# ScalarE copies turned probabilities before its exponentials, weight splits behind them are bunched into the short steps, latent keys are made in a row, reciprocals move ahead of a scaling

## What was changed

- `turned(step)` stands ahead of ScalarE's exponentials in the forgetting attention too, where it stood behind them and behind what goes beside.
- The quarters of a weight chunk that ScalarE splits beside an attention go into other steps: in the forgetting attention quarter 0, then 1 and 2, then 3 in three steps in a row instead of one in each of four; in the latent attention two, one, none and one.
- The eight latent products before the attention get another order and other banks: key pair 3 comes right behind key pair 2, its sums, roots and VectorE multiplications all come before the attention, and the waits of TensorE fit this. The roots of the last four query heads are taken in step 5 instead of 3.
- VectorE takes the reciprocal for the step before ahead of the multiplication of the maxima with the query roots (latent attention) and of what stands beside.

```diff
@@ -285,9 +285,9 @@
               "q": [16, 18, 20, 22], "k": [17, 19, 21, 23]}
         P2 = {"kv": 1, "rope": 2, "ql": [3, 4], "q": [5, 7, 9, 11], "k": [6, 8, 10, 12], "v0": 13, "v": [14, 15, 16, 17]}
         MLA = {name: n + 1 for n, name in enumerate(
-            ("k0", "q0", "q1", "k1", "q2", "q3", "k2", "q4", "q5", "v0", "k3", "v1", "v2", "v3", "q6", "q7"))}
-        MLA_BANKS = {"k0": bank[2], "q0": bank[3], "q1": bank[0], "k1": bank[1], "q2": bank[4], "q3": bank[5], "k2": bank[3], "q4": bank[0],
-                     "q5": bank[4], "v0": bank[2], "k3": bank[5], "v1": bank[1], "v2": bank[0], "v3": bank[4], "q6": bank[6], "q7": bank[4]}
+            ("k0", "q0", "q1", "k1", "q2", "q3", "k2", "k3", "q4", "q5", "v0", "v1", "v2", "v3", "q6", "q7"))}
+        MLA_BANKS = {"k0": bank[2], "q0": bank[3], "q1": bank[0], "k1": bank[1], "q2": bank[4], "q3": bank[5], "k2": bank[3], "k3": bank[0],
+                     "q4": bank[4], "q5": bank[5], "v0": bank[2], "v1": bank[1], "v2": bank[3], "v3": bank[4], "q6": bank[6], "q7": bank[5]}
         V2_BANKS = bank[4:6] + bank[0:2]
 
 
@@ -610,7 +610,7 @@
                 act.wait_ge(att.pv, unit(a, TB * (p + 1)))
                 act.activation(head_tiles(a, p)[0], HEADS_BANKS[p % 2][:, :], ACT.Copy).then_inc(heads.hi, 1)
 
-            def attend(a, prob, probT, neg_max, row_sum, col0, beside=None, before=None):
+            def attend(a, prob, probT, neg_max, row_sum, col0, beside=None):
                 def turned(step):
                     V, w = unit(a, step - TURN_LAG), width(step - TURN_LAG)
                     act.wait_ge(att.pt, V + 1)
@@ -619,10 +619,7 @@
                     act.activation(probT[V % 2][:, :, 0:w], TURN_BANKS[:, :, 0:w], ACT.Copy).then_inc(att.ptc, 1)
 
                 for step in range(STEPS + LAG):
-                    turning = TURN_LAG <= step < STEPS + TURN_LAG
-                    if before is not None:
-                        before(step)
-                    if turning and a:
+                    if TURN_LAG <= step < STEPS + TURN_LAG:
                         turned(step)
                     if step < STEPS:
                         V, w = unit(a, step), width(step)
@@ -635,8 +632,6 @@
                                            accum_out=row_sum[:, c:c + 1]).then_inc(att.exp, 1)
                     if beside is not None:
                         beside(step)
-                    if turning and a == 0:
-                        turned(step)
                     if step > TB + LAG - 1 and (step - LAG) % TB == 0:
                         heads_high(a, (step - LAG) // TB - 1)
                 heads_high(a, PAIRS - 1)
@@ -808,7 +803,8 @@
 
                 p, x = (step + 1) // TB, (step + 1) % TB
                 if 0 < p < PAIRS:
-                    split_quarter(7 + p, x, p1.mm, P1["k"][p])
+                    for y in ((0,), (1, 2), (3,), ())[x]:
+                        split_quarter(7 + p, y, p1.mm, P1["k"][p])
                 t = step - (STEPS - TB - 1)
                 if 0 <= t < 4:
                     act.wait_ge(p1.mm, P1["k"][PAIRS - 1])
@@ -953,26 +949,27 @@
             root_keys(0)
             square_head(3)
             square_keys(2)
+            root_keys(1)
+            square_keys(3)
             square_head(4)
-            root_keys(1)
+            root_keys(2)
+            root_heads(0, EARLY)
             square_head(5)
-            root_heads(0, EARLY)
             values(0)
-            square_keys(3)
-            root_keys(2)
+            root_keys(3)
             values(1)
-            root_keys(3)
             values(2)
             values(3)
 
             def heads_and_chunks(step):
                 if step < 2:
                     square_head(6 + step)
-                if step == 3:
+                if step == TB + 1:
                     root_heads(EARLY, HEADS)
-                if 4 <= step < 12:
-                    n, x = (step - 4) // 4, (step - 4) % 4
-                    split_quarter(base + 8 + n, x, mla.mm, (MLA["q7"], MLA["v3"])[n])
+                n = step // TB - 1
+                if 0 <= n < 2:
+                    for x in ((0, 1), (2,), (), (3,))[step % TB]:
+                        split_quarter(base + 8 + n, x, mla.mm, (MLA["q7"], MLA["v3"])[n])
 
             attend(2, prob2, probT2, neg_max2, row_sum2, 2 * STEPS, heads_and_chunks)
             residual_out(res_out2, norm_mlp2, BASE2["out"])
@@ -1151,16 +1148,20 @@
                             bias = (causal, rel[:, 2 * (step // TB) + e, :], chunk_mask)[a]
                             dve.tensor_tensor_reduce(prob[V % 4][:, e, 0:w], scores_banks(a, V)[e][:, 0:w], bias[:, T - w:T],
                                                      -1.0, FAR, ALU.add, ALU.min, neg_max[:, c + e:c + e + 1]).then_inc(att.raw if a == 2 else att.max, 1)
-                        if a == 2:
-                            dve.wait_ge(att.raw, 2 * step + 2)
-                            dve.tensor_tensor(neg_max[:, c:c + 2], neg_max[:, c:c + 2], rq[:, 2 * step:2 * step + 2], ALU.mult).then_inc(att.max, 2)
-                        if beside is not None:
-                            beside(step)
-                    if NORM_LAG <= step < STEPS + NORM_LAG:
+                    norming = NORM_LAG <= step < STEPS + NORM_LAG
+                    if norming:
                         v = step - NORM_LAG
                         V, w, c = unit(a, v), width(v), col0 + 2 * v
                         dve.wait_ge(att.exp, 2 * V + 2)
                         dve.reciprocal(row_sum[:, c:c + 2], row_sum[:, c:c + 2]).then_inc(att.rinv, 1)
+                    if step < STEPS:
+                        if a == 2:
+                            now = col0 + 2 * step
+                            dve.wait_ge(att.raw, 2 * step + 2)
+                            dve.tensor_tensor(neg_max[:, now:now + 2], neg_max[:, now:now + 2], rq[:, 2 * step:2 * step + 2], ALU.mult).then_inc(att.max, 2)
+                        if beside is not None:
+                            beside(step)
+                    if norming:
                         dve.wait_ge(att.rinv, V + 1)
                         dve.tensor_scalar(prob[V % 4][:, 0, 0:w], prob[V % 4][:, 0, 0:w], row_sum[:, c:c + 1], None, ALU.mult).then_inc(att.norm, 1)
                         dve.tensor_scalar(prob[V % 4][:, 1, 0:w], prob[V % 4][:, 1, 0:w], row_sum[:, c + 1:c + 2], None, ALU.mult).then_inc(att.norm, 1)
@@ -1404,10 +1405,11 @@
             query_head(2)
             query_head(3)
             key_heads(0)
+            key_heads(1)
             query_head(4)
-            key_heads(1)
+            key_heads(2)
             query_head(5)
-            key_heads(2)
+            key_heads(3)
 
             def heads_known(step):
                 if step == 0:
@@ -1416,8 +1418,6 @@
                     dve.wait_ge(mla.rq, 5)
 
             def last_heads(step):
-                if step == 0:
-                    key_heads(3)
                 if step in (1, 2):
                     query_head(5 + step)
 
@@ -1886,37 +1886,33 @@
             keys(2)
             query_sums(1)
             pe.wait_ge(mla.q, 2)
-            queries(4)
+            keys(3)
             key_sums(1)
             query_sums(2)
             pe.wait_ge(mla.q, 3)
+            queries(4)
+            key_sums(2)
+            query_sums(3)
+            pe.wait_ge(mla.q, 4)
             queries(5)
-            query_sums(3)
             pe.wait_ge(mla.k, 1)
             values(0)
-            pe.wait_ge(mla.q, 4)
-            keys(3)
-            key_sums(2)
+            key_sums(3)
             pe.wait_ge(mla.k, 2)
             values(1)
             pe.wait_ge(mla.rq, 1)
             query_sums(4)
             query_sums(5)
-            key_sums(3)
+            pe.wait_ge(mla.k, 3)
+            values(2)
             pe.wait_ge(mla.q, 5)
-            values(2)
-            pe.wait_ge(mla.q, 6)
             values(3)
 
             def latent_ready(step):
                 if step == 0:
-                    pe.wait_ge(mla.v, 1)
-                    pe.wait_ge(mla.k, 3)
+                    pe.wait_ge(mla.v, 3)
                 if step == 1:
-                    pe.wait_ge(mla.v, 3)
-                if step % TB == 0 and step >= 2 * TB:
-                    pe.wait_ge(mla.q, 2 * (step // TB) + 2)
-                    pe.wait_ge(mla.k, step // TB + 1)
+                    pe.wait_ge(mla.k, 4)
 
             def latent(p, i, e, out, w):
                 hd = 2 * p + e
@@ -1927,13 +1923,13 @@
                     pe.wait_ge(mla.root, 4)
                     queries(6)
                 if step == 1:
-                    pe.wait_ge(mla.v, 4)
+                    pe.wait_ge(mla.q, 6)
                     queries(7)
                 if step in (2, 3):
                     query_sums(4 + step)
                 if step == TURN_LAG:
                     pe.wait_ge(mla.q, 8)
-                    pe.wait_ge(mla.k, 4)
+                    pe.wait_ge(mla.v, 4)
```

## The program it belongs to

```python
def forgetting_attention(q, k, v, log_f):       # block 1, 8 heads of 64
    c = cumsum(log_f)
    logits = q @ k.T * Dh ** -0.5 + c_q - c_k   # causal
    return softmax(logits) @ v

def mla_attention(q, k, v):                     # block 2, 8 heads, q and k of 96, v of 64
    s = q @ k.T * Dq ** -0.5                    # masked by chunks of 64 keys
    return softmax(s) @ v

# latent queries, keys and values of block 2
q = rmsnorm(q_lat) @ w_q_up                     # 8 heads x 96
kv = rmsnorm(kv_lat) @ w_kv_up                  # 8 heads x (64 keys, 64 values)
q, k = rmsnorm(q), rmsnorm([k_nope, k_rope])    # over 96, per head
q, k = rope(q), rope(k)                         # the last 32 of 96
```

## The kernel as it stood

| what | value |
|---|---|
| median of 3 runs | 1207.99 us (1207.25 to 1208.44) |
| the profiled execution | 1207.41 us, span 1205.7 us |
| TensorE matmul (PE) busy | 1177.1 us, 98% |
| TensorE weight load (PEld) busy | 963.7 us, 80% |
| VectorE (DVE) busy | 578.6 us, 48% |
| ScalarE (ACT) busy | 507.3 us, 42% |
| GpSimd (POOL) busy | 452.2 us, 38% |
| forgetting attention | about 103 to 177 us of the span |
| chunk attention | about 685 to 719 us |
| latent preamble and latent attention | about 719 to 799 us |

### Its profile

How to read it: one execution, slowest core, us unless ns; L and a number is a source line. 1 busy time by engine, 2 the same in 40 slices (tenths; PEclk the granted TensorE clock), 3 DMA queues, 4 the chain that set the end, 5 groups by cost and what they waited for, 6 DMA issues and landing times.

```text
span 1205.7 us, 16189 instructions
## 1 busy us (share of the span) xinstructions
PE 1177.1 (98%) x5996; PEld 963.7 (80%) x5996; DVE 578.6 (48%) x1155; ACT 507.3 (42%) x791; POOL 452.2 (38%) x163
## 2 busy tenths in 40 slices
PE   6999989999999999999999999899999999999998
PEld 6887668988888888888878667678888888888887
DVE  7265355777777873312552476844633444331000
ACT  6342462633434343222454586833543334432110
POOL 5352133334443443444444300213443344434442
PEclk9999999999999999999999999999999999999999
DMA  8233122364455443223242110013222222222222
GB/s 295 88 105 105 35 71 96 118 228 174 187 209 207 176 166 102 96 96 107 88 153 105 53 36 1 36 36 105 80 95 104 104 91 83 104 72 96 96 96 94
DMA packets 27794, 132.38 MB, mean 110 GB/s; under 512 B 3296, under 2 KB 6496, under 8 KB 18784
## 3 DMA queue, kind: packets, MB, share of 16 engines
q1 hardware_dynamic: 25856, 129.25, 30.1%
q10 hardware_dynamic: 1888, 2.46, 0.7%
HBM read 129.60 MB, written 2.10 MB: 109 GB/s over the span
## 4 chain that ended last, share of the span: by engine, by line
PE 87%; issue 6%; DVE 3%; POOL 2%; ACT 1%; DMA 0%; DVEq 0%; SPq 0%; POOLq 0%
PE psum L1438 80%; PE psum L1525 2%; PE psum L1515 2%; POOL wl L460 1%; POOL wl L444 1%; DVE prob L1152 1%; PE psum L1835 1%; ACT prob L633 1%; PE psum L1923 1%; PE psum L1751 1%; DMA raw<-stream 0%; PE psum L1857 0%; DVE prob L1166 0%; PE psum L1716 0%; PE psum L1865 0%
## 5 line engine op out<-in xcount | busy, mean ns | idle before, releaser
L444 POOL TENSOR_TENSOR wl<-raw,wh 128x2048 fp32r<-128x2048 f32 (+2 forms) x94 | 389.6, 4145 | 563.9 <-ACT wh L555 293.7
L1438 PE MATMUL psum<-xh,wh 128*128 128x512 f32 (+1 forms) x1088 | 411.7, 378 | 16.4 <-POOL wl L484 9.3
L1438 PE MATMUL psum<-xl,wh 128*128 128x512 f32 (+1 forms) x1088 | 405.7, 373 | 0.0
L1438 PE MATMUL psum<-xh,wl 128*128 128x512 f32 (+1 forms) x1088 | 405.6, 373 | 0.0
L1438 PEld LDWEIGHTS psum<-xh,wh 128*128 128x128 f32 x1088 | 205.7, 189 | 59.5 <-POOL wl L484 9.3
L1438 PEld LDWEIGHTS psum<-xh,wl 128*128 128x128 f32 x1088 | 205.7, 189 | 35.9
L1438 PEld LDWEIGHTS psum<-xl,wh 128*128 128x128 f32 x1088 | 205.8, 189 | 35.1 <-issue 0.5
L1103 DVE SCALAR_TENSOR_TENSOR scratch<-psum,cols,scratch 128x511 f32<-128x511 f32 (+1 forms) x176 | 131.6, 748 | 196.3 <-ACT scratch L690 188.0
L555 ACT ACTIVATE wh<-raw 128x2048 fp32r<-128x2048 f32 (+1 forms) x52 | 91.1, 1752 | 258.2 <-PE psum L1438 258.2
L1438 PE MATMUL psum<-acth,wh 128*128 128x512 f32 (+1 forms) x374 | 141.0, 377 | 0.0
L1438 PE MATMUL psum<-acth,wl 128*128 128x512 f32 (+1 forms) x374 | 140.8, 377 | 0.0
(11 more groups left out here) (239 smaller groups left out, 1254.1 us busy)
## 6 DMA issues: line engine op xcount, KB each, us to landing
raw<-stream SPq DMA_DIRECT2D x70, 1024.0 KB, 4.7
ada_raw<-ada SPq DMA_DIRECT2D x48, 512.0 KB, 5.2
raw<-down SPq DMA_DIRECT2D x32, 704.0 KB, 4.1
raw<-stream SPq DMA_DIRECT2D x4, 512.0 KB, 4.7
outT<-h SPq DMA_DIRECT2D x8, 256.0 KB, 5.2
rel<-rel_tiles ACTq DMA_DIRECT2D x1, 1344.0 KB, 9.5
h<-xT SPq DMA_DIRECT2D x2, 512.0 KB, 5.8
h<-xT SPq DMA_DIRECT2D x1, 1024.0 KB, 10.1
```

The source lines that it names most:

```text
L444: pool.tensor_tensor(wl[slot][:, 0:w], raw[slot][:, 0:w], wh[slot][:, 0:w].bitcast(F32), ALU.subtract).then_inc(lo_done, 1)
L1438: ins = pe.matmul(out, lhs[a], rhs[b], start=first and n == 0, stop=last and n == 2)
```

## A guess before measuring

TensorE was taken to bound the kernel. Forgetting attention 2.2 + 1.7 + 1.2 = 5.1 us plus latent attention 1.6 us gave 6.7 us, less 0.7 us: 6.0 us faster, 1202.0 us, range 1199.3 to 1205.8.

## On the chip

The edit hardly moved the run time (-0.26%).

The changed kernel took 1205.69 us (median of 13 runs, 1205.51 to 1206.99); the kernel before, run beside it, 1208.83 us. The ratio is 0.9974, with a 95% interval of 0.9963 to 0.9984: 0.26% or about 3.1 us faster, where 6.0 us were forecast. One of the 13 runs of the kernel before took 1477.5 us; without it that kernel's median is 1208.64 us and the gain 2.9 us. The profiled executions lie closer together: spans of 1205.7 and 1204.0 us. The granted clock differs from run to run, and the kernel before varies more (17 later runs took 1207.1 to 1213.0 us with mean clocks from 1.000 down to 0.994; the changed kernel's 13 had 0.999 or 0.997).

What follows compares the result with a forecast made beforehand.

Steps and rivals of the forecast that it cites:

- new small waits: Whole kernel: a deduction of 0.7 us from the summed gain of 6.7 us.
- The term for the clock: Forgetting attention: the granted clock, 0.66 over 5 us behind the longest idle time, no longer falls; counted as 1.2 us.
- the copy moved ahead: Forgetting attention, steps 11 to 14: ScalarE's earlier copy removes most of TensorE's 2.9 us wait; counted as 2.2 us.
- earlier quarters: Forgetting attention: quarters finished one step earlier cover TensorE's 1.7 us wait for a weight chunk's low part; counted as 1.7 us.
- the last key pair, moved into the preamble, and the rest of the latent attention: Latent attention: keys made in VectorE's idle time; 1.2 us at the head, 0.4 us of the rest, 1.6 us in all.

## Afterwards

### Why the kernel gained half of what was forecast

The main cause: in the forgetting attention TensorE did gain about what was forecast, and gave nearly all of it back in front of the output product and at the lower clock behind it. It led by 4.67 us at the product with the values (165.83 instead of 170.50 us). The earlier splitting let GpSimd begin the last weight chunk's four subtractions at 163.8 instead of 168.7 us, beside VectorE's normalisation and its low part of the mixed tile. Three VectorE instructions took 1.35 us each instead of 0.69, 0.35 and 0.35 us, and TensorE waited 3.24 us for the last low part. Two experiments show it. With the quarters of that one chunk put back to one per step, GpSimd began at 166.5 us, the output product started at 168.45 instead of 170.17 us and the kernel took 1203.13 instead of 1205.69 us. With three of the four subtractions left out and ScalarE's order untouched it started at 168.17 us and the kernel took 1202.98 us. In all six profiled executions the product started 0.10 or 0.11 us behind the end of VectorE's last low part. So 1205.69 - 1203.13 = 2.6 us and 1205.69 - 1202.98 = 2.7 us hung on this place, the wait and the fall of the clock behind it together.

The Trainium skill's page "SBUF — State Buffer", section "Who interferes with whom", says that VectorE and GpSimd share one pair of SBUF ports, taken as an exclusive lock, and that a VectorE instruction contends for it if it has two SBUF inputs or runs in a two-port mode. The trace agrees: slowed were the subtraction with two SBUF inputs (0.69 to 1.35 us) and `tensor_scalar` from and to SBUF (0.35 to 1.35 us), while the mask that reads PSUM took 0.68 us at 168.10 us with GpSimd still busy. That `tensor_scalar` runs in a two-port mode here is inferred from its being slowed; no run shows the mode itself.

The step of the forecast that failed is its last term, 0.7 us for new small waits: the wait in front of the output product alone took 3.24 us where it had been 0.33 us. The term for the clock failed beside it. Point by point:

- That the copy moved ahead removes most of a 2.9 us wait (counted as 2.2 us): only in part. The waits for ScalarE's copies fell from 2.9 to 1.5 us, and behind them TensorE met the wait for VectorE. In the kernel with that one chunk's quarters late they fell to 1.0 us, by 1.9 us, close to what was counted. With the copy put back behind the exponentials, and the early quarters kept, the kernel took 1205.16 us, no slower than the changed one; but its output product started 1.80 us later and the clock was low at another place, so the copy's own worth stays open.
- That earlier quarters remove the 1.7 us wait for the weights of the next head pair: right. The 1.75 us of idling at 136.1 us are gone, and at the scores of step 12 TensorE led by 157.83 - 156.13 = 1.70 us. With the copy put back it led by 1.88 us there (155.95 us), so this lead does not come from the copy. What the step missed is that the same edit moves the last chunk's subtractions onto VectorE's fullest stretch. The trace names GpSimd's weights for the wait in front of the output product; but in the kernel with the late quarters GpSimd was busy until 172.2 us and the product started at 168.45 us, so it was VectorE's low part.
- That the clock no longer falls (counted as 1.2 us): wrong. The fall stayed, moved from 160-165 to 170-175 us, a loss of 1.7 us of full-speed time in both. Before, part of it was covered, as TensorE waited for ScalarE behind it (0.59 and 0.39 us); but ScalarE had idled 0.67 us at 163.63 us and 0.30 us at 166.76 us for masks whose scores TensorE made there, so up to about 1 us may have been passed on (an estimate from these two waits). After, it lies in dense products that nothing hides: TensorE's lead shrank from 1.75 to 0.24 us in it.
- That the last key pair, moved into the preamble, and the rest of the latent attention give 1.6 us: right in size, 1.54 us by the trace. The waits for copies in the last two attentions fell from 3.8 to 2.0 us, most of it the 1.65 us that the forecast laid to the key pair; no kernel moved the key pair alone. Two more kernels with this part changed took 111.59 and 111.61 us for the last two attentions, the changed one 111.63 us and the kernel before 113.17 us. The preamble made TensorE wait for no key root.
- That new small waits cost 0.7 us: the term that was much too small, by 2.2 us from this one wait (3.24 - 0.33 - 0.7).

The sum for the profiled pair: 0.17 us from the forgetting attention (685.23 - 685.06) and 1.54 us from the latent one, 1.7 us. The medians differ by 3.1 us. The rest probably goes with the clock: the kernel before had runs with mean clocks down to 0.994 at 1213.0 us, the changed one none below 0.997. With the forgetting attention's ScalarE order as before and the rest of the change kept, the kernel took 1209.31 us, ratio 0.9996 (0.9983 to 1.0008), with mean clocks of 0.994 to 1.000. So a part of the measured gain probably is fewer or shorter falls of the clock, thanks to the forgetting attention's part; how much was not isolated, nor what the reciprocals' new place is worth.

With most of that contention gone the forecast gain comes out as a ratio: 0.9953 with the late quarters and 0.9948 with the subtractions left out, where 6.0 us are 0.9950. That agreement is in part luck, as the median of the kernel before holds falls of the clock that the forecast did not count: between profiled executions the kernel with the late quarters, at a clock of 1.000, is 1207.41 - 1202.33 = 5.1 us ahead.

### What to carry to other kernels

When a wait of the bounding engine is removed, ask what the next instruction that it can't skip waits for: here a low part on VectorE, which no step of the sum had looked at. Work that is moved earlier on one engine starts its follower earlier too, so look at what runs beside the follower: four GpSimd subtractions of 1.3 us cost TensorE nothing at one place and held VectorE up by 2.7 us ahead of TensorE's next input at another. The place of a low clock counts as well: in the changed kernel 1.7 us of lost full-speed time in dense products cost 1.5 us, while before a part of as much was covered by waits for ScalarE.

### What the hardware showed

Beside GpSimd subtractions of 128x512 elements (1.27 us each when alone) VectorE's instructions on SBUF took 1.25 to 1.76 us, where alone they take 0.35 to 0.69 us. In the changed kernel all three took about 1.35 us, and an instruction that reads PSUM was not slowed (0.68 us). With a single subtraction left one instruction was slowed, and it ended 0.56 us behind the subtraction. It was not always VectorE that lost: in the kernel before a low part at 171.13 us kept its 0.69 us in the middle of GpSimd's row, and one of the four subtractions took 1.83 us.

TensorE's clock fell to half for a few microseconds after short idle times, and not after every one: in the kernel before, behind 1.96 us of idling that ended at 160.34 us, the granted clock was 0.50 from 161 to 164 us; with the last chunk's quarters late it stayed at 1.00 behind 1.95 us of idling that ended at 168.45 us. The kernel before had runs with mean clocks of 1.000 and of 0.994, and with them 1207.6 and 1213.0 us. At this level a difference of 0.2% is as much a matter of the clock as of the instructions' order.
